# Taking the peer_v rows out of the fixed distance to the peer_u rows in a two-layer transformer kernel

**Profiler page.** One profiled execution on the slowest core, in us unless ns is written; L12 is line 12 of the kernel. 1 busy time (PEld: TensorE's weight loads), 2 busy tenths in 40 slices (PEclk: granted clock), 3 DMA queues, 4 the chain that ended last, 5 costly groups with the idle time before them and its releaser, 6 DMA issues.

```text
span 4348.9 us, 37745 instructions
## 1 busy us (share of the span) xinstructions
PE 3554.2 (82%) x10578; PEld 1696.0 (39%) x10578; DVE 2553.8 (59%) x6439; ACT 958.6 (22%) x2479; POOL 2580.7 (59%) x2836
## 2 busy tenths in 40 slices
PE   6898989988887778888877999898888977777776
PEld 3544545444343233433422445453433422222222
DVE  1365557767564555656556555676666556556654
ACT  1222222213121122222221222222222212112110
POOL 0166446666665566766666554566666666666665
PEclk7799999999998999999999999999999999999999
DMA  7587899999999998999999889999999999999998
GB/s 246 209 280 283 290 370 354 371 381 359 347 363 376 403 401 338 353 342 371 376 382 368 321 303 345 343 368 378 387 342 360 366 366 376 366 372 370 376 364 335
DMA packets 472836, 1522.03 MB, mean 350 GB/s; under 512 B 60052, under 2 KB 78776, under 8 KB 472120
## 3 DMA queue, kind: packets, MB, share of 16 engines
q0 software_dynamic: 368640, 1342.34, 81.8%
q1 hardware_dynamic: 103992, 177.28, 11.3%
HBM read 1513.77 MB, written 5.67 MB: 349 GB/s over the span
## 4 chain that ended last, share of the span: by engine, by line
PE 36%; DMA 20%; POOL 18%; issue 14%; another core or an unknown queue 5%; DVE 5%; ACT 2%; SPq 1%; DVEq 0%; ACTq 0%; POOLq 0%
PE expert_sum L2142 20%; POOL expert_rows L1050 16%; DMA expert_rows<-in_peer_v,experts 14%; DMA expert_rows<-in_peer_u,experts 4%; PE work L1901 4%; PE work L2093 3%; DVE expert_rows L1804 2%; PE work L1844 2%; PE work L2037 1%; PE work L2108 1%; PE work L2064 1%; DMA weight_ring<-in_w_mod 1%; POOL stat_rstd L1000 1%; PE work L1873 1%
## 5 line engine op out<-in xcount | busy, mean ns | idle before, releaser
L2142 PE MATMUL expert_sum<-expert_rows,weight_diagonals 128*128 128x512 f32 x5080 | 2512.4, 625 | 593.9 <-DMA expert_rows<-in_peer_v,experts 457.8
L1804 DVE CUSTOM_DVE_ANT_0 expert_rows<-expert_rows,tokens 128x1024 f32<-128x1024 f32 x1280 | 1557.6, 1217 | 976.4 <-DMA expert_rows<-in_peer_u,experts 851.0
L1050 POOL DMA_INDIRECT expert_rows<-in_peer_v,experts x1280 | 1229.7, 961 | 1062.3 <-PE expert_sum L2142 653.7
L2142 PEld LDWEIGHTS expert_sum<-expert_rows,weight_diagonals 128*128 128x128 f32 x5080 | 916.9, 196 | 1846.2 <-issue 1686.3
L1050 POOL DMA_INDIRECT expert_rows<-in_peer_u,experts x1280 | 1216.1, 950 | 443.4 <-issue 357.9
L1334 ACT ACTIVATE weight_diagonals<-ident,expert_weights 128x128 f32<-128x128 f32 x1270 | 444.9, 392 | 651.9 <-PE expert_sum L2142 234.9
L1901 PE MATMUL work<-weight_ring,h_or_mixed 128*128 128x384 f32 (+3 forms) x800 | 250.6, 468 | 4.5 <-DMA weight_ring<-in_w_in 4.5
L1844 PE MATMUL work<-ident,scratch 128*128 128x128 f32 (+1 forms) x782 | 132.8, 292 | 101.5 <-DVE scratch L1434 38.3
L1901 PEld LDWEIGHTS work<-weight_ring,h_or_mixed 128*128 128x128 f32 x800 | 145.8, 193 | 108.5 <-issue 53.0
L1844 PEld LDWEIGHTS work<-ident,scratch 128*128 128x128 f32 (+1 forms) x782 | 100.7, 147 | 200.0 <-issue 82.1
L1273 ACT ACTIVATE scratch<-work,neg_max 128x640 f32<-128x640 f32 (+3 forms) x120 | 77.3, 644 | 411.1 <-DVE neg_max L1595 264.4
(11 more groups left out here) (180 smaller groups left out, 2529.7 us busy)
## 6 DMA issues: line engine op xcount, KB each, us to landing
weight_ring<-in_w_mod SPq DMA_DIRECT2D x24, 2048.0 KB
weight_ring<-in_w_out SPq DMA_DIRECT2D x16, 2048.0 KB
weight_ring<-in_peer_wq SPq DMA_DIRECT2D x16, 2048.0 KB
expert_rows<-in_peer_u,experts POOLq DMA_INDIRECT x1280
expert_rows<-in_peer_v,experts POOLq DMA_INDIRECT x1280
weight_ring<-in_w_in SPq DMA_DIRECT2D x12, 1536.0 KB
weight_ring<-in_w_in SPq DMA_DIRECT2D x4, 2048.0 KB
weight_ring<-in_t_pool SPq DMA_DIRECT2D x4, 2048.0 KB
```

The source lines that it names most:

```text
L1050: g.indirect_dma_start(buffer, None, table, bass.IndirectOffsetOnAxis(ap=idx_st[:, col:col + 1], axis=0),).then_inc(row_in, 16)
L1804: v_.tensor_tensor_reduce(out=u_ring[r % U_RING], in0=u_ring[r % U_RING], in1=tokens[:, :], scale=1.0, scalar=0.0, op0=ALU.mult, op1=ALU.a ...
L2142: ins = t_.matmul(acc[:, hf * 512:(hf + 1) * 512], diags[:, at * P:(at + 1) * P], v_buffer(row)[:, hf * 512:(hf + 1) * 512], start=first = ...
```

**Starting point.**

| what | before |
|---|---|
| median of 3 runs | 4354.13 us (4343.95 to 4357.57) |
| the profiled execution's own time | 4350.69 us |
| its span | 4348.9 us |
| TensorE busy | 3554.2 us (82%) |
| VectorE busy | 2553.8 us (59%) |
| ScalarE busy | 958.6 us (22%) |
| GpSimd busy | 2580.7 us (59%) |
| bytes moved by DMA, mean rate | 1522.03 MB, 350 GB/s |
| share of 16 DMA engines' span, indirect queue / ordinary queue | 81.8% / 11.3% |

**Reference program.**

```python
def one_block(xb):
    n = xb.shape[0]
    q = (xb @ wq).reshape(n, PEER_HEADS, 2, half)
    s = jnp.einsum('nhpk,pmk->nhpm', q, sub_keys, preferred_element_type=jnp.float32)
    sv, si = lax.top_k(s, PEER_TOPK)
    ...
    top_s, top_j = lax.top_k(cand_s, PEER_TOPK)
    e = jnp.take_along_axis(cand_i, top_j, axis=-1)
    g = jax.nn.softmax(top_s, axis=-1)
    act = jax.nn.gelu(jnp.einsum('nd,nhkd->nhk', xb, u[e], preferred_element_type=jnp.float32))
    return jnp.einsum('nhk,nhkd->nd', (g * act).astype(v.dtype), v[e])
...
x = x + g1 * (jnp.concatenate([o_na, o_pool, o_mla], axis=-1) @ lp['w_out'])
h2 = modulate(rms_norm(x, lp['norm2']), sh2, sc2)
x = x + g2 * peer(h2, lp['peer_wq'], lp['peer_subkeys'], lp['peer_u'], lp['peer_v'])
```

**Patch.** The v rows become steps of their own in the program's order, for the gather ("vg") and for the diagonal, product and sum ("v"). A table, `V_COUNT`, says how many v rows are done by a given u row: none by row 19, 28 by row 112, 381 by row 400, then one for one to row 661, 28 more by row 760, one for one to row 980, and the rest by the end, where the distance is 20 again. The rings for the expert numbers and the weights grow from 4 and 2 units of 16 rows to 10 units each; the two tiles of vectors, one for each layer, become one. Of the v rows 60 to 339 VectorE now multiplies and adds every fourth (not the first four of a block) into a tile in SBUF, and adds that to the PSUM sum at the block's end. The diagonal of a v row is made two v rows ahead of it.

```diff
-V_LAG, DIAG_LAG = 20, 18
-SHARED_ROWS = ((ALL_ROWS - 20, ALL_ROWS),)
+V_LAG, DIAGS_AHEAD = 20, 2
+WEIGHT_UNITS = 10
+V_COUNT = ((19, 0), (112, 28), (400, 381), (661, 642), (760, 670), (980, 890), (ALL_ROWS - 1, ALL_ROWS - 20))
+SHARED_ROWS = ((60, 340, 4), (ALL_ROWS - 20, ALL_ROWS, 2))
 def added_by_dve(row):
-    return row % 2 == 1 and any(a <= row < e for a, e in SHARED_ROWS)
+    if row % BLOCK_ROWS < 4:
+        return False
+    return any(a <= row < e and row % every == every - 1 for a, e, every in SHARED_ROWS)
+DVE_ROWS = [r for r in range(ALL_ROWS) if added_by_dve(r)]
+SHARED_BLOCKS = {r // BLOCK_ROWS for r in DVE_ROWS}
 def shared_block(n):
-    return any(a // BLOCK_ROWS == n for a, e in SHARED_ROWS)
+    return n in SHARED_BLOCKS
+def v_rows_by(r):
+    if r >= ALL_ROWS - 1:
+        return min(r - (V_LAG - 1), ALL_ROWS)
+    if r < V_COUNT[0][0]:
+        return 0
+    (r0, n0), (r1, n1) = next((a, b) for a, b in zip(V_COUNT, V_COUNT[1:]) if a[0] <= r < b[0])
+    return min(n0 + (r - r0) * (n1 - n0) // (r1 - r0), r - (V_LAG - 1))
...
+def row_slot(r):
+    done, now = v_rows_by(r - 1), v_rows_by(r)
+    out = []
+    if V_LAG - V_RING <= r < V_LAG:
+        out += [("vg", r - V_LAG + V_RING)]
+    out += [("vg", j + V_RING) for j in range(done, now) if j + V_RING < ALL_ROWS]
+    out += [("row", r)]
+    for j in range(done, now):
+        out += [("v", j)]
+        if j > 2 and (j - 2) % BLOCK_ROWS == BLOCK_ROWS - 1:
+            out += finish_block((j - 2) // BLOCK_ROWS)
+    if r == ALL_ROWS + V_LAG + 1:
+        out += finish_block(LAYERS * NB - 1)
+    return out
 def row_steps(first, end):
...
+    return [step for r in range(first, end) for step in row_slot(r)]
+def finish_block(n):
+    return [("fin", n), ("st", n)]
...
-        rows = [sb(f"vec_rows{l}", P) for l in range(LAYERS)]
+        rows = sb("vec_rows", P)
...
-        idx_st = sb("experts", 4 * TOPK, u32)
+        idx_st = sb("experts", WEIGHT_UNITS * TOPK, u32)
...
-        wgt = sb("expert_weights", 2 * TOPK)
+        wgt = sb("expert_weights", WEIGHT_UNITS * TOPK)
...
-                v = r - V_LAG + V_RING
...
                 if r + U_RING < ALL_ROWS:
                     row_u(r + U_RING)
+            def v_gather(v):
+                i, no = v_place[v]
+                if no:
+                    pool.wait_ge(*v_done(v_turns[i][no - 1]))
+                elif i >= V_RING:
+                    pool.wait_ge(u_done, ALL_ROWS - U_RING + i - V_RING + 1)
+                gather(peer_v, v_buffer(v), v_fills(v), v)
             does = {"nx": norm, "pr": project, "up": queries_up, "kv": keys_up, "us": rope_queries,
-                    "ks": rope_keys_of, "row": expert_row}
+                    "ks": rope_keys_of, "row": expert_row, "vg": v_gather}
...
-                if 0 <= r - DIAG_LAG < ALL_ROWS and not added_by_dve(r - DIAG_LAG):
-                    diagonal(r - DIAG_LAG)
                 if r == 1:
                     gate_exp(1)
                 if k == 10 and unit + 2 < UNITS:
                     gate_exp(unit + 2)
-                past = r - V_LAG
-                if past >= 0 and past % BLOCK_ROWS == BLOCK_ROWS - 1:
-                    n = past // BLOCK_ROWS
-                    if shared_block(n):
-                        return
+            def v_row(j):
+                for row in range(j + DIAGS_AHEAD if j else 0, min(j + DIAGS_AHEAD + 1, ALL_ROWS)):
+                    if not added_by_dve(row):
+                        diagonal(row)
+                n = j // BLOCK_ROWS
+                if j % BLOCK_ROWS == BLOCK_ROWS - 1 and not shared_block(n):
                     if n:
                         sc.wait_ge(*x_updated.done(("fin", n - 1)))
-                    sc.wait_ge(*summed.done(past))
+                    sc.wait_ge(*summed.done(j))
                     a_.activation(block_sum[:, :], acc[:, :], ACT.Copy).then_inc(sum_copied, 1)
...
-                if unit >= 4:
-                    for last in all_v_done((unit - 3) * TOPK - 1):
+                if unit >= WEIGHT_UNITS:
+                    for last in all_v_done((unit - WEIGHT_UNITS + 1) * TOPK - 1):
                         dve.wait_ge(*last)
-                v_.tensor_scalar(idx_st[:, of_unit(unit)], tk["flat"], float(layer * NEXP), None,
+                v_.tensor_scalar(idx_st[:, of_unit(unit, WEIGHT_UNITS)], tk["flat"], float(layer * NEXP), None,
...
+                if unit >= WEIGHT_UNITS:
+                    dve.wait_ge(diag_ready, summed.at(last_by_pe((unit - WEIGHT_UNITS + 1) * TOPK - 1)))
+                v_.tensor_tensor(wgt[:, of_unit(unit, WEIGHT_UNITS)], gel[:, mine], gate_st[:, of_unit(unit)],
...
-                unit, k = divmod(row, TOPK)
-                col = unit % 2 * TOPK + k
-                first = added.no.get(row - 2) is None
+                unit, col = row // TOPK, weight_col(row)
+                before = prior(DVE_ROWS, row)
+                first = before is None or before // BLOCK_ROWS != row // BLOCK_ROWS
...
-                past = r - V_LAG
-                if past >= 0 and added_by_dve(past):
-                    add_row(past)
-                n = past // BLOCK_ROWS
-                if past >= 0 and past % BLOCK_ROWS == BLOCK_ROWS - 1 and shared_block(n):
-                    for last in all_v_done(past):
+            def v_row(j):
+                if added_by_dve(j):
+                    add_row(j)
+                if j % BLOCK_ROWS == BLOCK_ROWS - 1 and shared_block(j // BLOCK_ROWS):
+                    for last in all_v_done(j):
                         dve.wait_ge(*last)
                     v_.tensor_tensor(block_sum[:, :], acc[:, :], block_sum[:, :], ALU.add).then_inc(sum_copied, 1)
...
+            def v_row(row):
+                if added_by_dve(row):
+                    return
+                n, first = divmod(row, BLOCK_ROWS)
+                if first == 0 and n:
+                    pe.wait_ge(sum_copied, n)
+                pe.wait_ge(diag_ready, summed.at(row))
+                pe.wait_ge(*v_landed(row))
+                at = (summed.at(row) - 1) % DIAGS
+                for hf in range(2):
+                    ins = t_.matmul(acc[:, hf * 512:(hf + 1) * 512], diags[:, at * P:(at + 1) * P],
+                                    v_buffer(row)[:, hf * 512:(hf + 1) * 512],
+                                    start=first == 0, stop=row == last_of_pe[n])
+                ins.then_inc(summed.sem, 1)
```

More of the change, by code:

```diff
@@ L323, in blend @@
     return out + other[j:]
-def row_steps(first, end):
[L328 to L331, removed]
-        if past >= 0 and past % BLOCK_ROWS == BLOCK_ROWS - 1:
-            out += [("fin", past // BLOCK_ROWS), ("st", past // BLOCK_ROWS)]
-    return out
+def row_slot(r):
[12 more added lines that the diff above has]
+    return out
+def row_steps(first, end):
+    return [step for r in range(first, end) for step in row_slot(r)]
+def finish_block(n):
+    return [("fin", n), ("st", n)]
 def weave(first, end, mixer):
@@ L340, in weave @@
     out, i, done, n = [], 0, 0.0, end - first
-    for step in row_steps(first, end):
-        out += [step]
-        if step[0] != "row" or step[1] % TOPK == TOPK - 1:
+    for r in range(first, end):
+        out += row_slot(r)
+        if r % TOPK == TOPK - 1:
             continue
-        share = total * (step[1] - first + 1) / n
+        share = total * (r - first + 1) / n
         while i < len(mixer) and done + cost(mixer[i]) / 2 <= share:
@@ L615, in build, with of_unit, weight_col @@
         acc = ctx.enter_context(nc.psum_tensor("expert_sum", [P, D], f32))
-        def of_unit(unit):
-            return slice(unit % 4 * TOPK, (unit % 4 + 1) * TOPK)
+        def of_unit(unit, n=4):
+            return slice(unit % n * TOPK, (unit % n + 1) * TOPK)
+        def weight_col(row):
+            return row // TOPK % WEIGHT_UNITS * TOPK + row % TOPK
         plan = whole_order()
@@ L723, in build @@
         setup = sem("setup")
-        ROWS_CLEARED, IDENT_CLEARED, IDENTITY, SKT_CLEARED, IOTA_I, SET_UP = 2, 3, 5, 7, 8, 9
+        ROWS_CLEARED, IDENT_CLEARED, IDENTITY, SKT_CLEARED, IOTA_I, SET_UP = 1, 2, 4, 6, 7, 8
         work_cleared, picker = sem("work_cleared"), sem("picker_step")
@@ L755, in build @@
         summed = Steps(sem("v_rows_summed"), pe_rows)
-        added = Steps(sem("v_rows_added"), [r for r in range(ALL_ROWS) if added_by_dve(r)])
+        added = Steps(sem("v_rows_added"), DVE_ROWS)
         idx_ready, gelu_ready, weights_ready = sem("experts_ready"), sem("gelu_ready"), sem("expert_weights_ready")
@@ L817, in v_done, with last_by_pe @@
             return added.done(row) if added_by_dve(row) else summed.done(row)
+        def last_by_pe(row):
+            return max(r for r in pe_rows if r <= row)
         def all_v_done(row):
-            last_pe = max(r for r in pe_rows if r <= row)
+            last_pe = last_by_pe(row)
             theirs = [r for r in added.no if r <= row]
@@ L851, in load_vectors @@
```

(27 more changed lines are left out.)

**After the run.** New time over old: 1.0306, so slower.

The changed kernel took 4491.32 us (median of 8 runs, 4478.61 to 4501.18) against 4355.85 us of the kernel before in the same comparison. The ratio is 1.0306, with a 95% interval of 1.0286 to 1.0325: the change costs 135 us.

A forecast was written before the change was run, and what follows sets the result against it. TensorE was taken to bound the fronts and DMA the tail; 95 and 98 us saved less 72 and 75 us returned, some 23 us net per front, gave 4354 - 46, or 4308 us; predicted 4310 us, range 4264 to 4354 us.

The forecast's parts named there:

- The adds on VectorE: First catch-up: about 68 late v rows given to VectorE at 1.22 us each, 83 us, off the path.
- about 95% of a v row's 1.94 us on TensorE comes off the fronts' path: Both fronts: 99 and 103 us of TensorE taken out, about 95% of it off the path, 95 and 98 us.
- The price of the return: Where moved gathers come back: half a pair, 1.42 us each, 72 and 75 us for the two fronts' rows.
- The way to the other side that was named: Mixer's chain: v matmuls only filled gaps; fronts shrink 50 us each, catch-ups pay 72 and 75; 4401 us; slower 0.15.

**Why the prediction was wrong.**

The prediction was 4310 us and faster; the kernel took 4491 us and is slower by 3.1%. It said that v rows (gather, product and sum of a `peer_v` row) put off from the fronts, the stretches around rows 0 to 112 and 664 to 760 where the mixer's projections are woven in, save there nearly all of their time on TensorE, and cost less than that where they come back.

**The main cause.** A v row that is put off saves 0.76 us in a front and costs 1.49 us where it comes back. With 135 of these rows left out altogether the kernel took 4251 us against 4354 us, so their absence is worth 103 us; with the rows moved as in the change, but none of them added by VectorE, it took 4452 us, so their return costs 201 us. The trace of that last kernel shows it in its place: against the old order it is 60 and 55 us faster over the two fronts, and 103 and 100 us slower over the two stretches where the rows return (112 to 400, and 980 to the end). The adds on VectorE cost the rest: 39 us on top of the moved rows (4491 against 4452 us), and 23 us in the order of before (4382 against 4359 us, which is the new kernel with the old order and without the adds). So the change is made up of -103, +201 and +39 us.

**The step that failed: that about 95% of a v row's 1.94 us on TensorE comes off the fronts' path.** This put the saving at 193 us for 104 rows, or 1.86 us a row; 0.76 us was measured. TensorE's busy share of 0.89 in the first front was read as "TensorE sets the pace". With the rows left out, 85 us of v products went away in the first front (rows 19 to 92), and the front got 46 us shorter. TensorE's other work took 18 us longer, while the granted clock fell from 0.96 to 0.87, and TensorE was idle for 21 us more, 14 of them before the mixer's transposes, which wait for VectorE and ScalarE. Nor was it TensorE's time alone: with the products gone and the gathers kept, the kernel saved 0.4%, with the gathers gone and products on constant data in place of the others 1.0%, and with both gone 2.4%. Which part of the gathers holds a front, their issue on GpSimd or the DMA, stays open.

On the clock: where TensorE had less work in the first front, its mean granted clock was 0.87, and with products on constant data in place of those taken away it was 0.98; a mean between the levels of 1.2 and 2.4 GHz is time spent at both. The traces agree with the Trainium skill, page "TensorE: Matmul & The Clock Gate", section "What's actually happening": "the default state is throttled, and activity releases the throttle".

**The price of the return: right for one row, incomplete in the count.** Half a pair of gathers, 1.42 us, was close to the measured 1.49 us: where the rows come back the DMA share is 0.97 and the same 800 us hold 560 gathers in place of 562, so each late gather pushes out another. But only the 51 and 53 rows put off by the end of each front were charged, 147 us, while the table of the change puts off 65 and 71, and all of them return: 201 us. The saving was counted for the same 104 rows, so the count did not turn the sign: at the prediction's own prices all 136 rows save 251 us and cost 193 us, which is faster still. (95% of 99 us is 94 and not 95, which changes nothing.)

**The adds on VectorE: forecast as neutral, measured as a loss.** They were priced at 83 us of an engine with idle time, and took 1.27 us each. VectorE had the time, but the same rows (112 to 400) took 28 us longer with the adds alone, with 57 us less work on TensorE, at a clock of 0.88 in place of 0.95 and a DMA share of 0.96 in place of 0.98. What the trace shows is that a v buffer stays taken until VectorE, in its fixed order, comes to the add: GpSimd waited 66.5 us for that. Its waits for TensorE fell by 49 us at the same time, so this is not all loss. How the 28 us divide between these waits and the lower clock is not shown; no run took either away singly.

**The way to the other side that was named** (v products only filled gaps in the mixer's chain, 4401 us) was nearer in kind, but too small by 90 us: it took 50 us off each front, close to the 60 and 55 us that were measured, and then 147 us for the return in place of 201, and nothing for the adds. That v products only filled gaps is not what the runs show either: in the first front, the products alone were worth 25 us of 53.

**What to carry to other kernels.**

Work that is moved between stages is to be priced at both ends, by what the stage gives up when the work is gone, and not by the time that one engine spends on it. Here the fronts, with DMA at 0.82 and 0.88, were the cheap place for the gathers, and the tail, with DMA at 0.97, the dear one: moving bytes out of a stage where DMA had room made the kernel longer, since that stage did not shrink by a gather's time for each. And an engine that was 89% busy in a stage of interleaved chains was not the only one that paced it: leave the work out once, without giving it back, and see what the stage gives up.

**What the runs showed of the hardware.**

With the v rows of the fronts left out, TensorE's other work got slower: with about 48 v rows fewer in the first front the granted clock went from 0.96 to 0.87, and the mean of the mixer's 128x512 products in one group went from 595 to 693 ns, while another group stayed at 592 ns. That took back 18 of the 85 us that had been saved. With products on constant data in their place the clock was 0.98 and the first of these groups was back at 596 ns.
